# Decoder layer on eight cores: 128-row scores by zero padding, four more places for raw weights, later key masks, an earlier copy of p

### Which function is being tuned?

```python
h = x + 0.5 * swiglu(rms_norm(x, ffn1_norm), ffn1_w_gate, ffn1_w_up, ffn1_w_down)     # 1024 -> 2816 -> 1024
z = rms_norm(h, mix_norm) @ w_in + b_in      # q, k, v of mixer A (12 heads of 64), of mixer B (8 q, 2 kv heads), 2 gates
ya = dilated_attention(aq, ak, av, rel_bias)                 # three groups of 4 heads, dilation 1, 4, 16
yb = sliding_window_sink_attention(bq, bk, bv, sinks, rel_bias)
merged = sigmoid(ga) * (ya @ w_branch_a) + sigmoid(gb) * (yb @ w_branch_b)
h = h + merged @ w_out
h = h + 0.5 * swiglu(rms_norm(h, ffn2_norm), ffn2_w_gate, ffn2_w_up, ffn2_w_down)
return rms_norm(h, final_norm)
# per head: logits = q k^T / 8 + bias; masked; p = exp(logits - max); out = p v / sum(p)
```

### What was edited?

Scores: q of mixer A lies in tiles with one head each, its 64 rows filled up by 64 rows of zeros, and k stays whole; for mixer B k is padded and q stays whole. So all score products have 128 rows and the same columns as before. POOL writes the zeros (12 memsets of q, 4 of k) behind its mask adds, ACT writes the high parts of q in eight pieces and DVE their low parts. The mask adds wait for the low part of the fifth Q unit. Four places for raw weights open earlier or are new (13, 14, 15 new; 6 and 15 from `U_FF2` on, 10, 7 and 11 from `U_FF2 + 7`, 12 from `U_FF2 + 11`). In the heads' DVE program p's copy goes behind the first low part of a head and ahead of the others. The final gain is loaded later.

```diff
@@ -197,10 +197,10 @@
-SLOTS_FROM = {U_GATE + 2: (8, 9), U_BRANCH_A: (3, 4, 5), U_FF2 + 4: (10, 6, 7, 11, 12)}
-SLOTS_UNTIL = {U_BRANCH_A: (9,), U_FF2 + 4: (8,)}
-RAW_SLOTS = 13
+SLOTS_FROM = {U_GATE + 2: (8, 9), U_BRANCH_A: (3, 4, 5), U_OUT: (13, 14), U_FF2: (15, 6), U_FF2 + 7: (10, 7, 11), U_FF2 + 11: (12,)}
+SLOTS_UNTIL = {U_BRANCH_A: (9,), U_FF2 + 7: (8, 13), U_FF2 + 16: (14,), U_FF2 + 24: (15,)}
+RAW_SLOTS = 16
 SPLIT_ROWS, SHORT_ROWS, TWO_PARTS = (4, 5), (6, 7), (9,)
@@ -375,6 +375,7 @@
     raw[10], raw[11], raw[12] = (place(f"raw{s}", [P, UNIT], at(k)) for s, k in ((10, 11), (11, 77), (12, 85)))
+    raw[13], raw[14], raw[15] = (place(f"raw{s}", [P, UNIT], at(k)) for s, k in ((13, 113), (14, 121), (15, 129)))
     beside = [place(f"beside{s}", [P, KT, T], at(22 + 22 * s)) for s in range(2)]
     acc = place("acc", [P, T], at(212.25))
@@ -388,18 +389,24 @@
     k_at = {2: 77, 1: 81, 0: 84, "B": 87}
     kT = {g: place(f"kT{g}", k_shape[g], at(k_at[g])) for g in KEYS}
     kTl = {g: place(f"kTl{g}", k_shape[g], at(k_at[g]), f32r) for g in KEYS}
-    kTh = {g: place(f"kTh{g}", k_shape[g], at(k), f32r) for g, k in ((2, 13), (1, 17), (0, 13), ("B", 17))}
+    kTh = {g: place(f"kTh{g}", k_shape[g], at(k), f32r) for g, k in ((2, 13), (1, 17), (0, 13))}
+    kBh = place("kBh", [P, 2, 3, P], at(17), f32r)
+    kBl = xh[:, 0:6, P:2 * P].rearrange("p (a k) n -> p a k n", a=2)
     v = {g: place(f"v{g}", [P, KEYS[g] // P, LOCAL_V if g == 0 else SLOTS * HD], at(k)) for g, k in ((2, 88.5), (1, 92.5), (0, 95.5))}
     b_q = place("b_q", [P, Q_COLS], at(100))
-    qTh = place("qTh", [P, 10, NQ], at(100), f32r)
-    qTl = {"A": place("qTlA", [P, 6, NQ], at(10), f32r), "B": place("qTlB", [P, 4, NQ], at(20), f32r)}
+    qA = {g: tuple(place(f"qA{g}{n}", [P, 2, 2, NQ], at(k), f32r)[:] for n, k in zip("hl", where)) for g, where in ((2, (69.5, 213.5)), (1, (10, 20)))}
+    qA[0] = tuple(xh[:, first:first + 4, 0:P].rearrange("p (t a) n -> p t a n", a=2) for first in (0, 4))
+    qB = tuple(place(f"qB{n}", [P, 4, NQ], at(k), f32r)[:] for n, k in (("h", 100), ("l", 102)))
     bias_2 = place("bias_2", [P, SLOTS, KEYS[2]], at(105))
     bias_1 = place("bias_1", [P, SLOTS, KEYS[1]], at(113))
     bias_l = place("bias_l", [P, SLOTS + B_HEADS, 2, OTHER], at(119))
     b_v = place("b_v", [P, A_HEADS * HD + P], at(66))
     hq = place("hq", [P, D_MODEL], at(209.5))
-    gates, b_gate = beside
+    gates = b_gate = beside[1]
     q = place("q", [P, Q_COLS], at(0))
     sp = [place(f"sp{s}", [P, BANK], at(2 * s)) for s in range(3)]
     pt = [place(f"pt{s}", [P, 4, NQ], at(6 + 2 * s)) for s in range(2)]
@@ -419,7 +426,7 @@
     act2 = place("act2", [P, D_FF], at(105))
     aTh = place("aTh", [P, FT, NQ], at(116), f32r)
     aTl = place("aTl", [P, FT, NQ], at(0), f32r)
-    square2 = place("square2", [P, BANK], at(127))
+    square2 = place("square2", [P, BANK], at(74.25))
     hq_gain = place("hq_gain", [P, BANK], at(19))
     result = place("result", [P, D_MODEL], at(129))
     f_gain = place("f_gain", [P, D_MODEL], at(133))
@@ -492,6 +499,7 @@
         job_done, job_scaled, job_biased, hq_done, hq_out, qt_done, qt_out, q_low, key_low, pair_used = (
             sem(n) for n in ("job_done", "job_scaled", "job_biased", "hq_done", "hq_out", "qt_done", "qt_out", "q_low", "key_low", "pair_used"))
+        q_padded, k_padded = sem("q_padded"), sem("k_padded")
         qk_done, max_done, negm_done, exp_done, t_done, pv_done = (
             sem(n) for n in ("qk_done", "max_done", "negm_done", "exp_done", "t_done", "pv_done"))
@@ -552,6 +560,17 @@
                 return op_low_pool, o - POOL_OPS.start + 1
             return op_low, o + 1 - (len(POOL_OPS) if o >= POOL_OPS.stop else 0)
+        def q_parts():
+            for n, (g, b, first, t) in enumerate(((2, 7, 0, 0), (1, 7, 2, 0), (0, 5, 0, 0), ("B", 5, 2, 0), ("B", 6, 0, 2))):
+                for a in range(2) if g != "B" else (None,):
+                    part = slice(a * HD, (a + 1) * HD) if a is not None else slice(0, P)
+                    to = [x_[part, :, a, :] if a is not None else x_[:, t:t + 2, :] for x_ in (qA[g] if a is not None else qB)]
+                    yield g, b, to, bank[b][part, first * NQ:(first + 2) * NQ].rearrange("p (j q) -> p j q", q=NQ)
+        def half_of(a):
+            return slice(a * HD, (a + 1) * HD)
         def op_slot(o):
             return (o + OP_TURN) % OP_SLOTS
@@ -582,9 +601,9 @@
-                    sp_.wait_ge(*{3: (job_scaled, len(JOBS)), 4: (job_done, len(JOBS)), 5: (job_done, len(JOBS)), 6: (merged_done, 2),
+                    sp_.wait_ge(*{3: (job_scaled, len(JOBS)), 4: (job_done, len(JOBS)), 5: (job_done, len(JOBS)), 6: (qk_done, HEADS),
                                   7: (merged_done, 2), 8: (max_done, SLOTS), 9: (pv_done, SLOTS), 10: (part_done, 4), 11: (mt_done, 2),
-                                  12: (wo_done, 4)}[s])
+                                  12: (wo_done, 4), 13: (max_done, SLOTS + 6), 14: (max_done, A_HEADS + 3), 15: (max_done, HEADS)}[s])
                 if s in SPLIT_ROWS:
                     pieces = [(raw_of(u)[:, a], stream[u].rearrange("p (a k n) -> p a k n", a=2, k=KT)[:, a]) for a in range(2)]
                 elif s in TWO_PARTS:
@@ -716,6 +735,7 @@
             pool.dma_start(b_v[:], bias_v.partition_broadcast(P)).then_inc(b_v_in, 16)
             pool.wait_ge(mask_in, 16)
+            pool.wait_ge(w_low, U_KVQ + 5 - U_DOWN)
             pool.wait_ge(bias_2_in, 16)
             add_mask(range(SLOTS), 0, KEYS[2])
             pool.wait_ge(bias_1_in, 16)
@@ -723,10 +743,37 @@
             pool.wait_ge(bias_l_in, 16 * 4)
             add_mask(range(2 * SLOTS, HEADS), LOCAL, 2 * OTHER)
+            padded = [0]
+            def pad(*views):
+                for a, view in enumerate(views):
+                    if padded[0]:
+                        pool.wait_ge(q_padded, padded[0])
+                    padded[0] += 1
+                    nc.gpsimd.memset(view[half_of(1 - a)].bitcast(f32), 0.0).then_inc(q_padded, 1)
+            pool.wait_ge(masked, HEADS)
+            pool.wait_ge(hq_done, 2)
+            for g in (2, 1):
+                for t in qA[g]:
+                    pad(t[:, :, 0, :], t[:, :, 1, :])
+            pool.wait_ge(job_done, JOBS.index(("v", 2, 0)) + 1)
+            for t in qA[0]:
+                pad(t[:, :, 0, :], t[:, :, 1, :])
             pool.wait_ge(job_done, JOBS.index(("v", 1, 2)) + 1)
+            pool.wait_ge(qk_done, 2 * SLOTS)
+            pool.wait_ge(q_padded, 12)
+            for n, t in enumerate((kBh, kBl)):
+                for a in range(2):
+                    if n or a:
+                        pool.wait_ge(k_padded, 2 * n + a)
+                    nc.gpsimd.memset(t[half_of(1 - a), a, :, :].bitcast(f32), 0.0).then_inc(k_padded, 1)
             pool.dma_start(b_gate[:, :, 0:BANK // 2], bias_gate.partition_broadcast(P).rearrange("p (k n) -> p k n", k=KT)).then_inc(b_gate_in, 16)
-            pool.wait_ge(yt_low, 2)
+            pool.wait_ge(w_low, max(u for u in range(N_UNITS) if RAW[u][0] == 15) - U_DOWN + 1)
             pool.dma_start(f_gain[:], final_gain.partition_broadcast(P)).then_inc(final_in, 16)
             pool.wait_ge(final_in, 16)
@@ -942,6 +989,14 @@
                 if g in (0, "B"):
                     act.wait_ge(qk_done, SLOTS if g == 0 else 2 * SLOTS)
+                if g == "B":
+                    act.wait_ge(job_done, JOBS.index(("v", 1, 2)) + 1)
+                    for a in range(2):
+                        part = half_of(a)
+                        nc.scalar.activation(kBh[part, a, :, :], kT[g][part, 0, :].rearrange("p (k n) -> p k n", n=P), ACT.Identity,
+                                             bias=b_k[part, c:c + 1]).then_inc(job_biased, 1)
+                    return
                 nc.scalar.activation(kTh[g][:, i, :], kT[g][:, i, :], ACT.Identity, bias=b_k[:, c:c + 1]).then_inc(job_biased, 1)
@@ -959,10 +1014,11 @@
                         act.wait_ge(hq_done, c + 1)
                         nc.scalar.activation(hq[:, c * BANK:(c + 1) * BANK], bank[5 + c][:], ACT.Copy).then_inc(hq_out, 1)
                 if i == 6:
-                    for n, (b, count) in enumerate(Q_TILES):
-                        act.wait_ge(qt_done, n + 1)
-                        nc.scalar.activation(qTh[:, 4 * n:4 * n + count, :], bank[b][:, 0:count * NQ].rearrange("p (j q) -> p j q", q=NQ), ACT.Copy,
-                                             scale=HD ** -0.5).then_inc(qt_out, 1)
+                    for g, b, to, src in q_parts():
+                        act.wait_ge(qt_done, {7: 1, 5: 2, 6: 3}[b])
+                        if g == 0:
+                            act.wait_ge(job_done, JOBS.index(("v", 2, 0)) + 1)
+                        nc.scalar.activation(to[0], src, ACT.Copy, scale=HD ** -0.5).then_inc(qt_out, 1)
                     key_bias(3)
                     key_bias(4)
             for j in (9, 10):
@@ -1045,6 +1101,9 @@
```

(49 more changed lines are left out.)

### What did one profiled run look like?

One profiled execution on the slowest core, in us unless ns is written; L12 is line 12 of the kernel. 1 busy time (PEld: TensorE's weight loads), 2 busy tenths in 40 slices (PEclk: granted clock), 3 DMA queues, 4 the chain that ended last, 5 costly groups with the idle time before them and its releaser, 6 DMA issues.

```text
span 791.7 us, 11036 instructions; the slowest of 8 cores (782.7 to 791.7 us)
## 1 busy us (share of the span) xinstructions
PE 760.8 (96%) x4388; PEld 708.5 (89%) x4388; DVE 548.3 (69%) x656; ACT 369.4 (47%) x491; POOL 182.9 (23%) x133
## 2 busy tenths in 40 slices
PE   5899999999999999999999999999999998999986
PEld 2799999999999999999999999879899786788864
DVE  3796878788888888554337634668443689998865
ACT  4564434443444334253235333543423467687654
POOL 2303535353534444000001202595000000000000
PEclk9799999999999999999999999999999899999999
DMA  8311545441312122193111215683351837999992
GB/s 245 131 55 56 168 139 162 135 156 53 105 57 86 74 66 94 54 291 140 55 53 60 100 54 176 201 263 109 137 182 55 265 125 230 324 310 318 284 328 100
DMA packets 43098, 118.72 MB, mean 150 GB/s; under 512 B 2339, under 2 KB 26947, under 8 KB 33159
## 3 DMA queue, kind: packets, MB, share of 16 engines
q1 hardware_dynamic: 41048, 110.76, 42.7%
q0 software_dynamic: 1856, 7.25, 3.4%
q10 hardware_dynamic: 144, 0.01, 0.0%
HBM read 117.44 MB, written 7.13 MB: 157 GB/s over the span
## 4 chain that ended last, share of the span: by engine, by line
PE 81%; DVE 9%; DMA 6%; ACT 2%; issue 1%; SPq 1%; DVEq 0%; ACTq 0%
PE bank L1542 26%; PE bank L1544 25%; PE bank L1543 25%; DMA raw<-stream 6%; DVE wl L1086 5%; ACT wh L756 2%; PE bank L1767 1%; SPq L597 1%; PE bank L1754 1%; PE bank L1583 1%; DVE rstd L1096 1%; DVE x L1103 0%; PE bank L1562 0%; PE bank L1693 0%; DVE uTl L1453 0%
## 5 line engine op out<-in xcount | busy, mean ns | idle before, releaser
L1086 DVE TENSOR_TENSOR wl<-raw,wh 128x2048 fp32r<-128x2048 f32 x57 | 134.4, 2365 | 37.7 <-ACT wh L756 37.5
L756 ACT ACTIVATE wh<-raw 128x2048 fp32r<-128x2048 f32 x57 | 108.7, 1912 | 52.6 <-PE bank L1544 30.2
L1542 PE MATMUL bank<-xh,wh 128*128 128x352 f32 (+2 forms) x368 | 121.2, 329 | 0.0
L1544 PE MATMUL bank<-xh,wl 128*128 128x352 f32 (+2 forms) x368 | 120.7, 328 | 0.0
L1543 PE MATMUL bank<-xl,wh 128*128 128x352 f32 (+2 forms) x368 | 119.8, 326 | 0.0
L1542 PE MATMUL bank<-B_h,op_h 128*128 128x352 f32 x304 | 100.9, 332 | 4.7 <-DVE B_l L1108 4.7
L1544 PE MATMUL bank<-T_h,op_l 128*128 128x352 f32 x320 | 103.6, 324 | 0.0
L1542 PE MATMUL bank<-T_h,op_h 128*128 128x352 f32 x320 | 103.4, 323 | 0.0
L1543 PE MATMUL bank<-T_l,op_h 128*128 128x352 f32 x320 | 102.8, 321 | 0.0
L1544 PE MATMUL bank<-B_h,op_l 128*128 128x352 f32 x304 | 100.1, 329 | 0.0
L1543 PE MATMUL bank<-B_l,op_h 128*128 128x352 f32 x304 | 99.6, 328 | 0.0
(11 more groups left out here) (224 smaller groups left out, 1590.2 us busy)
## 6 DMA issues: line engine op xcount, KB each, us to landing
raw<-stream SPq DMA_DIRECT2D x78, 1024.0 KB, 8.8
beside<-stream SPq DMA_DIRECT2D x16, 512.0 KB, 8.9
bias_rep<-bias_rows SPq DMA_DIRECT2D x5, 1280.0 KB
beside<-stream SPq DMA_DIRECT2D x6, 1024.0 KB, 17.9
x<-xT SPq DMA_DIRECT2D x8, 352.0 KB, 8.3
x<-xT SPq DMA_DIRECT2D x2, 1408.0 KB, 13.0
bias_l<-bias_rep POOLq DMA_DIRECT2D x2, 768.0 KB, 14.5
raw<-stream SPq DMA_DIRECT2D x4, 256.0 KB, 10.3
```

The source lines that it names most:

```text
L756: nc.scalar.activation(like_raw(wh[w_slot(u)], u), raw_of(u), ACT.Copy).then_inc(w_high, 1)
L1086: nc.vector.tensor_tensor(to, whole, hi, ALU.subtract).then_inc(w_low, 1)
L1542: nc.tensor.matmul(out, w[0], x_[0], start=first, stop=False, skip_group_check=True)
L1544: return nc.tensor.matmul(out, w[1], x_[0], start=False, stop=last, skip_group_check=True)
```

### How long did it take before?

| | us |
|---|---|
| median of 2 runs | 810.02 (806.82 to 813.22) |
| profiled execution | 793.87, span of the slowest core 791.7 (all cores 782.7 to 791.7) |
| busy in the span | PE 760.8, DVE 548.3, ACT 369.4, POOL 182.9 |
| POOL's mask adds on core 7 | from 514.07 us on: 8 of 128x512 in 16.13, then 12 of 128x384 in 15.84 |
| low part of one weight unit (`wl`, DVE), from 490 us on | median 2.29, longest 3.52 |
| share of DMA time, 600 to 620, 620 to 640, 640 to 660, 660 to 680, 680 to 700, 700 to 720, 720 to 740, 740 to 760, 760 to 791 us | 0.25, 0.77, 0.39, 0.97, 0.99, 0.99, 1.02, 0.96, 0.55 |
| busy PE in the 20 us from 700, 720 and 740 us on | 20.00, 20.00, 17.26 |
| busy DVE in the 20 us from 660, 680 and 700 us on | 18.58, 19.42, 18.22 |

### Did it help?

New time over old: 0.9852, so faster.

With the change the kernel takes 0.9852 of the time before, 95% interval [0.983, 0.9874], about 12 us less. The medians of all executions were 794.94 us against 808.45 us.

A forecast was written before the change was run, and what follows sets the result against it. PE was taken to bound Q, K, V and attention, then DVE up to 700 us, PE up to 740 us, then the weight stream. Four terms summed to 11 us of 810, giving 799 us, range 788 to 809.

The forecast's parts named there:

- scores: All heads' score products: with 128 rows about 0.2 us per head goes away, at most 4 us in 20 heads, counted 2.5.
- key masks: Chain ahead of the heads: two low parts of weights take 6.83 us beside POOL; later masks give back 1.5 us.
- the copy of p: DVE at 615 us: p's copy ahead of a 2.28 us low part gives 2 us, up to 3 more by clock; counted 3.
- weight places: Second feed-forward's end: four more units loaded before 660 us free the last chain from a 14.23 us transfer; 4 us back.
- The way to a slower kernel: First scores (557 us): zeros' memsets behind POOL's masks end 10 us late and the clock falls, giving 822 us.

### Why was the prediction right, and where its terms were off?

The forecast was 799 us for a kernel of 810 us, a gain of 11 us, with a range of 788 to 809 us, from four terms: scores 2.5, key masks 1.5, the copy of p 3, weight places 4 us. The measured median is 794.94 us. The kernel gained about 12 us (0.9852 of the time before, interval [0.983, 0.9874]), within 2%; 0.9852 of 810.02 us is 798 us. The total fits, but three of its terms were mis-sized and one, the copy of p, counted as gone a wait that only moved.

**The main cause** is the weight stream in the second feed-forward. Before, the DMA engines were full only from 660 us on, and the stream held the end. With places 13, 14 and 15 new and place 6 open earlier, units are loaded while the heads still run: the stream is full from 620 us on, DMA moves 14.61 MB instead of 8.74 MB between 600 and 660 us, and PE no longer waits for weights at the end. The tail, from the first sum of h with the output of w_out to the end, fell from a median of 113.5 us to 106.9 us. With the places of before put back, and the final gain loaded early as before, it was a median of 112.5 us, a loss of 5.6 us. With the gain left late and two of the new places kept, but opened no earlier than the old ones, it was 112.9 us. So the earlier start is the cause, and not the number of units under way. The step said 4 us and was too small by 1.6 to 2.6 us. It read PE's idle time on the slowest core, core 7, as 2.7 us in one window and about as long again before the end. That was right, as PE idled 5.4 us less there with the change, but it counted only 4 of it. And idle time isn't all that waiting costs: the same 476 products also took 1.9 us less busy time with the waits gone, so that core's tail became 7.3 us shorter.

**The scores** are the second cause. The step counted 0.2 us per head, only the two late starts behind the 64-row product, and 2.5 us in all. The measured switch is 0.34 us per head, since the first 64-row product behind the product of p and v, and the scores themselves, are late as well. With only the rows of the scores put back to 64 the middle, from the transposes of q to that first sum, took 138.6 us instead of 134.2 us where the clock held: 4.4 us. That is less than 20 times 0.34 us, as PE then waits 2.1 us more for exponentials. The Trainium skill, "TensorEngine Tiling (Array Packing)", section "Key Properties", says that "Changing tiling mode (not just tile) drains the TensorE". The traces agree: only the products at a change from 128 to 64 rows or back and the one right behind are late (0.26 and 0.28 us from start to start behind the scores), and with one shape the distance is 0.17 to 0.18 us.

**The copy of p** is the step that failed. It was to give 2 us and up to 3 us more from the clock, counted as 3. On DVE the copy stood behind two subtractions that make low parts of weights, and was to go between them. With the copy put back behind both the middle took the same 134.2 us on three cores and 1.0 to 1.4 us more on five, where the clock fell. So the 2 us of waiting came back nowhere. The read of the wait was right, PE did wait 1.55 us for the copy, but the step didn't look at what PE needs next: the low part of mixer B's keys is still behind both low parts of weights, so PE waits 1.50 us for it instead. Of the clock's 3 us there is this much: in the kernel before it fell behind that wait on one core of eight, the slowest one, whose middle was 3.1 us longer (141.28 against 138.2 us), and in the changed kernel on none of eight in one profile and on one in another. Whether the copy's place has a part in that stays open.

**The masks** were to give 1.5 us and gave 0.6: without the wait the stretch to the transposes of q took 30.7 us, with it 30.1. Of the two long low parts of weights on DVE only the second was held up by masks (3.37 us, now 2.28); the first was held up by POOL's adds of squares, which stay (3.5 us both times). And of the 1.1 us only 0.6 us reached PE, which had waited 0.37 us for that low part. The Trainium skill, "Trainium Architecture — The Big Picture", section "What this means for kernel authors", says that of the engines' ways to SBUF only the port pair shared by DVE and GpSimd contends, and as an exclusive lock. The trace agrees that both engines lose: the low part took 3.37 us beside mask adds and 2.28 us without, and one mask add took 3.3 us beside a low part and 1.0 us alone. Eight of them took 16.17 us, and 13.01 us when started later.

**The way to a slower kernel**, 822 us from zeros that come too late for the first scores, didn't happen. The zeros end at 550 us, some 6 us ahead of the first scores (555.59 us), because the later masks ran faster and made up for their start.

The total came out closer than its terms, and that is luck: two were too small by 1.9 and about 2 us, two too large by 0.9 and 2 to 3 us.

### What carries over to other kernels?

When a late stage is held by a full DMA stream, look for the place in the program where its engines are idle, and free memory there; two more buffers in the full stretch gave nothing here. Count a change of matmul rows at every border, ahead of, inside and behind the odd product; padding with zeros cost PE nothing here, where the columns stay. Before a step is moved out of a wait, ask what the waiting engine needs next from the same queue.

### What did the hardware show that was not expected?

- A border between 64-row and 128-row products costs PE 0.34 us per head in all, which isn't seen in the durations of the products (0.33 to 0.44 us either way) but in the distance of their starts.
- A wait of PE of one to two microseconds near 615 us is followed by a stretch at the lower clock on some cores and not on others of the same run: with 64-row scores on four of eight cores (1.5 us of loss each), with p's copy behind on five of eight (1.0 to 1.4 us), with the change on one of eight in one profile and on none in another. What decides it stays open.
- The tail, once the stream didn't hold it, took 106.79 to 107.23 us on all eight cores; while it did, the cores of one run differed by 3 to 5 us.
